# Expert gate product by a seven-product 2x2 block scheme on 16-row groups, with gate and down pieces alternating

**Trace summary.** The page is one execution under the profiler, slowest core; times in us unless marked ns, Lnnn a source line. Parts: engine busy times, 40 slices in busy tenths (PEclk is TensorE's granted clock), DMA queues, the critical chain, the costliest instruction groups (busy, mean ns, idle before and its releaser), DMA issues.

```text
span 1994.6 us, 53556 instructions
## 1 busy us (share of the span) xinstructions
PE 1951.7 (98%) x24626; PEld 1612.3 (81%) x24626; DVE 454.7 (23%) x892; ACT 239.0 (12%) x426; POOL 276.2 (14%) x316
## 2 busy tenths in 40 slices
PE   8999999999987999999999999999999999999997
PEld 5888899999873667777777777887888888888885
DVE  3532431232644111102111111111102111111113
ACT  4332333122330000000000000000000000000001
POOL 3032019000311010101101010110101101010111
PEclk9999999999988999999999999999999999999999
DMA  9244542312368999999999999999999999999996
GB/s 341 84 161 143 175 128 67 102 64 85 111 248 338 416 409 418 408 419 410 419 409 408 419 408 421 410 408 418 409 418 410 419 409 408 419 408 420 410 405 241
DMA packets 149500, 649.51 MB, mean 326 GB/s; under 512 B 9980, under 2 KB 54904, under 8 KB 133064
## 3 DMA queue, kind: packets, MB, share of 16 engines
q1 hardware_dynamic: 134576, 617.71, 77.0%
q0 software_dynamic: 14688, 30.98, 5.3%
q10 hardware_dynamic: 184, 0.06, 0.0%
HBM read 633.45 MB, written 15.38 MB: 325 GB/s over the span
## 4 chain that ended last, share of the span: by engine, by line
PE 66%; DMA 2%; issue 1%; POOL 1%; DVE 0%; POOLq 0%; SPq 0%; ACT 0%; DVEq 0%
PE bank L2049 44%; PE bank L2124 21%; DMA ring<-in_w_exp_down_dram 1%; DMA acc_scratch<-out_rows,idx_scatter 1%; PE bank L2163 0%; DMA y_tile<-acc_scratch 0%; DMA x_g<-h_scratch,idx_all 0%; POOL g_q L741 0%; POOL acc_scratch L754 0%; POOL y_tile L783 0%; DVE hid_t L1587 0%; POOLq L238 0%; SPq L542 0%; POOL x_g L721 0%; POOL out_dram L791 0%
## 5 line engine op out<-in xcount | busy, mean ns | idle before, releaser
L2049 PE MATMUL bank<-ring,xs_t 128*32 128x352 f32 x12288 | 934.2, 461 | 4.7 <-DVE xs_t L1532 4.7
L2049 PEld LDWEIGHTS bank<-ring,xs_t 128*32 128x32 f32 x12288 | 683.2, 110 | 236.2 <-issue 23.9
L2124 PE MATMUL bank<-ring,hid_t 128*32 128x256 f32 x8184 | 461.0, 379 | 0.0
L2124 PEld LDWEIGHTS bank<-ring,hid_t 128*32 128x32 f32 x8184 | 398.7, 110 | 49.4
L1581 DVE TENSOR_TENSOR hid<-silu_g,bank 128x352 f32<-128x352 f32 x96 | 44.3, 517 | 769.6 <-PE bank L2049 769.6
L1096 ACT ACTIVATE silu_g<-bank 128x352 f32<-128x352 f32 x96 | 37.6, 465 | 1304.0 <-PE bank L2049 1304.0
L746 POOL TENSOR_TENSOR small<-kpow 128x2 f32<-128x2 f32 x31 | 14.2, 459 | 1172.2 <-DVE out_rows L1611 1141.1
L1587 DVE STREAM_TRANSPOSE hid_t<-hid 128x352 f32<-128x352 f32 x93 | 69.1, 795 | 354.8 <-PE bank L2124 354.8
L1723 PE MATMUL bank<-act_hi,wt_hi 128*128 128x320 f32 x448 | 138.8, 310 | 0.8 <-DVE rtmp L1390 0.8
L1723 PE MATMUL bank<-act_lo,wt_hi 128*128 128x320 f32 x448 | 138.4, 309 | 0.0
L1723 PE MATMUL bank<-act_hi,wt_lo 128*128 128x320 f32 x448 | 138.4, 309 | 0.0
(11 more groups left out here) (302 smaller groups left out, 1539.1 us busy)
## 6 DMA issues: line engine op xcount, KB each, us to landing
ring<-in_w_exp_gate_dram SPq DMA_DIRECT2D x128, 1408.0 KB, 16.5
ring<-in_w_exp_up_dram SPq DMA_DIRECT2D x128, 1408.0 KB, 16.5
ring<-in_w_exp_down_dram SPq DMA_DIRECT2D x96, 1536.0 KB, 9.3
ring<-in_w_exp_down_dram SPq DMA_DIRECT2D x32, 1024.0 KB, 15.6
raw_t<-in_w_ada_dram SPq DMA_DIRECT2D x16, 1024.0 KB, 5.3
raw_t<-in_w_in_dram SPq DMA_DIRECT2D x14, 1024.0 KB, 5.1
a_raw<-in_w_ada_dram SPq DMA_DIRECT2D x8, 1024.0 KB, 16.0
raw_t<-in_w_branch_gate_dram SPq DMA_DIRECT2D x8, 1024.0 KB, 5.6
```

The costliest lines, as they stand in the source:

```text
L2049: ins = mm(bank[UP_BANK[x] if up else x][c * Q:(c + 1) * Q, 0:FC], xs_t[:, x, k * Q:(k + 1) * Q], w[:, kk, c * FC:(c + 1) * FC], start=k = ...
L2124: ins = mm(bank[6 + x // 2][c * Q:(c + 1) * Q, x % 2 * DC:(x % 2 + 1) * DC], hid_t[:, f, x * Q:(x + 1) * Q], w[:, j, c * DC:(c + 1) * DC], ...
```

**Timings so far.**

| | value |
|---|---|
| measured time, three runs | 1996.13 us median (1995.8 to 1998.24) |
| span of the profiled execution | 1994.6 us |
| granted TensorE clock, mean of the span | 0.991 of full speed |
| TensorE matmul (PE) busy | 1951.7 us, 98% |
| VectorE / ScalarE / GpSimd busy | 454.7 / 239.0 / 276.2 us |
| from 800 to 1950 us: PE busy, clock | 1150.00 of 1150.00 us, 1.00 |
| from 800 to 1950 us: VectorE busy | 170.97 us |
| from 800 to 1950 us: mean busy share of the 16 DMA engines, rate | 1.02, 412 GB/s |
| last looped down pieces on PE | from 1954.63, for 12.74 us |

**Computes.**

```python
def expert_choice_moe(h, w_router, w_gate, w_up, w_down):
    B, L, D = h.shape                                  # D 1024; L 512 (latent) and 128 (context)
    cap = max(1, EC_CAPACITY_FACTOR * L // N_EXPERTS)  # 64 rows and 16 rows of each expert
    aff = jax.nn.softmax(jnp.einsum('bld,de->ble', h, w_router).astype(jnp.float32), axis=-1)
    gate, idx = lax.top_k(jnp.swapaxes(aff, 1, 2), cap)
    xs = jax.vmap(lambda hb, ib: hb[ib])(h, idx)
    hid = jax.nn.silu(jnp.einsum('becd,edf->becf', xs, w_gate)) * jnp.einsum('becd,edf->becf', xs, w_up)
    out = jnp.einsum('becf,efd->becd', hid, w_down) * gate[..., None].astype(h.dtype)   # EXPERT_FF 2816
    return jax.vmap(lambda ob, ib: jnp.zeros((L, D), ob.dtype).at[ib.reshape(-1)].add(ob.reshape(-1, D)))(out, idx)
```

**Patch.** The gate product alone takes another form. The 64 latent rows make four groups of 16, and for each pair of 128-deep slices of the contraction the product of rows, depth and width is written as a 2x2 block product with seven block products in place of eight. The stationary operand is a "unit" of two 16-row groups (32 columns, ten units for each gate piece, the 16 context rows riding in the free halves); the moving operand is 176 wide in place of 352. Six of the ten moving operands are sums or differences of weight blocks, each 128 x 704 values, which VectorE forms for each gate piece in a ring of eight buffers (`sums`); the other four are blocks as they land. ScalarE evicts and VectorE combines the partial results (`combine`) before the SiLU. The padding rows take no part in the gate product. Gate and down pieces alternate on TensorE and in the ring (g0 d0 g1 d1 g2 d2 d3 g3), and the four up pieces follow. SyncE no longer waits for the final reads of the accumulated rows (`s_fin`) before the last four down loads, and GpSimd starts those reads after the last combination (`e_comb`). The end takes two down pieces for all three groups and then the other two group by group.

```diff
@@ -57,14 +57,22 @@
...
-UP_BANK = (5, 3, 4)
+UP_BANK = (5, 6, 7)
+FN = FC // 2
+STEP = (("g", 0), ("d", 0), ("g", 1), ("d", 1), ("g", 2), ("d", 2), ("d", 3), ("g", 3), ("u", 0), ("u", 1), ("u", 2), ("u", 3))
+POS = {piece: t for t, piece in enumerate(STEP)}
+N_SUM, SUM_SLOTS = 6, 8
+SUMS = ((1, 0, 0, 0, -1), (0, 1, 1, 1, -1), (1, 0, 1, 1, 1), (0, 0, 0, 1, 1), (0, 0, 1, 1, 1), (0, 1, 1, 0, 1))
+V2, V1, V4, V3, V5, V6, R11, R12, R22, R21 = range(10)
+SUM_AT = ((2, 0), (2, FN), (3, 0), (3, FN), (4, 0), (4, 0))
+OWN_AT = ((R11, 0, 0, 0, 0), (R22, 0, FN, 1, 1), (R21, 1, 0, 1, 0), (R12, 1, FN, 0, 1))
...
@@ -373,6 +383,24 @@
...
+        sums = at("sums", A + 36864, [P, SUM_SLOTS, 4, FN])
+        own_low = at("own_low", A + 59392, [P, 2, FN])
+        xu_a, xu_b = at("xu_a", 12288 + 8192, [P, KT // 2, 16, Q // 2]), at("xu_b", 98304 + 11264, [P, KT // 2, 4, Q // 2])
+        xs_n = at("xs_n", 171008, [P, NX, KT * Q])
+        v_pair, own_sum, v_back = (at(n, dead + 18816 + 1408 * i, [P, 2, FN]) for i, n in enumerate(("v_pair", "own_sum", "v_back")))
+        v_both = at("v_both", dead + 29184, [P, FN])
+        gate_p = at("gate_p", dead + 30496, [P, FTH, Q // 2])
+        low, high, minus_high = kpow[:, 4:5], kpow[:, 5:6], kpow[:, 6:7]
+
+        def unit(u):
+
+            both = xu_a[:, :, 2 * u:2 * u + 2, :] if u < 8 else xu_b[:, :, 2 * u - 16:2 * u - 14, :]
+            return both.rearrange("p i g t -> p i (g t)")
+
+        def low_and_next_high(u):
+
+            return xu_a[:, :, 2 * u:2 * u + 4:3, :] if u < 8 else xu_b[:, :, 0:4:3, :]
...
@@ -548,10 +578,11 @@
                     if half and t == EARLY - FIRST:
                         for lt in range(NT):
                             sp.wait_ge(s_h2w[lt], 16)
-                    if t < 8:
-                        gate_up(s + t, slot, t // 4, t % 4, e, half, 1 - half)
+                    kind, i = STEP[t]
+                    if kind == "d":
+                        down(s + t, slot, i, e_down, 1 - half)
                     else:
-                        down(s + t, slot, t % 4, e_down, 1 - half)
+                        gate_up(s + t, slot, int(kind == "u"), i, e, half, 1 - half)
...
-            for lt in range(NT):
-                sp.wait_ge(s_fin[lt], 16)
             for i in range(4):
                 down(STEPS * RING - 4 + i, FIRST + i, i, NE - 1, 1)
...
             with pool.Fori(0, NE - 1) as e:
                 expert(e)
+            pool.wait_ge(e_comb, STEPS)
             pool.dma_start(fg_b[:], final_norm_g.rearrange("(a n) -> a n", a=1).to_broadcast([P, D])).then_inc(s_fg, 16)
...
+            def unit_copies(e, src):
+
+                x0, x1 = (src[:, x, :].rearrange("p (i k t) -> p i k t", k=2, t=Q) for x in range(2))
+                own = src[:, 2, :].rearrange("p (i k t) -> p i k t", k=2, t=Q)
+                lo, hi = slice(0, Q // 2), slice(Q // 2, Q)
+                nc.scalar.activation(unit(V1)[:, :, lo], x0[:, :, 0, lo], ACT.Copy)
+                nc.scalar.activation(unit(V1)[:, :, hi], x1[:, :, 1, hi], ACT.Copy, scale=-1.0)
+                nc.scalar.activation(unit(V2)[:, :, lo], x1[:, :, 1, lo], ACT.Copy)
...
+
+            def evictions(r):
+
+                n = 10 * r
+                act.wait_ge(e_used, RING * r + RING + FIRST + POS["g", 3] + 1)
+                act.wait_ge(e_comb, r + 1)
+                act.wait_ge(e_hid, NX * r + NX)
+                nc.scalar.activation(v_both[:], bank[4][:, 0:FN], ACT.Copy).then_inc(e_evict, 1)
+                nc.scalar.activation(own_low[:, 0, :], bank[0][:, FN:FC], ACT.Copy, scale=low).then_inc(e_evict, 1)
+                nc.scalar.activation(own_low[:, 1, :], bank[0][:, 0:FN], ACT.Copy, scale=low).then_inc(e_evict, 1)
+                nc.scalar.activation(v_back[:, 0, :], bank[2][:, FN:FC], ACT.Copy).then_inc(e_evict, 1)
+                nc.scalar.activation(v_back[:, 1, :], bank[2][:, 0:FN], ACT.Copy).then_inc(e_evict, 1)
+                nc.scalar.activation(silu_g[:, 2, :], bank[0][:, 0:FC], ACT.Copy).then_inc(e_evict, 1)
+                act.wait_ge(e_evict, n + 6)
+                act.wait_ge(e_pair, 7 * r + 2)
+                for c in range(4):
+                    rows = slice(c * Q, c * Q + Q // 2)
+                    nc.scalar.activation(silu_g[rows, 2, :], bank[1][rows, 0:FC], ACT.Copy).then_inc(e_evict, 1)
+
+            def silu(r):
+
+                act.wait_ge(e_pair, 7 * r + 6)
+                nc.scalar.activation(silu_g[:, 0:2, :], silu_g[:, 0:2, :], ACT.Silu).then_inc(e_silu, 1)
+                act.wait_ge(e_comb, r + 2)
+                nc.scalar.activation(gate_p[:], gate_p[:], ACT.Silu).then_inc(e_silu, 1)
+
+            def up_copy(r):
+
+                act.wait_ge(e_used, RING * r + RING + FIRST + RING)
+                nc.scalar.activation(silu_g[:, 2, :], bank[UP_BANK[2]][:, 0:FC], ACT.Copy).then_inc(s_up2, 1)
+
+            def even_step(e):
+
+                evictions(2 * e)
+                silu(2 * e)
+                act.wait_ge(s_xn2, e + 1)
+                unit_copies(e, xs_n)
...
+                for j in range(2):
+                    ins = nc.scalar.activation(xs_t[:, 2, :].rearrange("p (k t) -> p k t", t=Q)[:, :, j * Q // 2:(j + 1) * Q // 2],
+                                               half, ACT.Copy)
+                ins.then_inc(e_xt, 2)
+
...
+            for x in range(NX):
+                nc.scalar.activation(silu_g[:, x, :], bank[x][:, 0:FC], ACT.Silu).then_inc(e_silu if x < 2 else e_comb, 1)
+            with act.Fori(0, NE - 1) as e:
+                even_step(e)
+                odd_step(e)
+            evictions(STEPS - 2)
+            silu(STEPS - 2)
+            up_copy(STEPS - 2)
...
@@ -1548,9 +1645,105 @@
             def x_transpose(e):
 
                 dve.wait_ge(e_gath, 16 * NX * e + 32)
+                dve.wait_ge(e_xt, 2 * e)
                 for x in range(NX):
-                    ins = transpose_rows(x)
-                ins.then_inc(e_xt, 2)
+                    ins = transpose_rows(x, xs_n)
+                ins.then_inc(s_xn2, 1)
+                dve.wait_ge(s_xn2, e)
+
+            def unit_sums(src, n):
+
+                x0, x1 = (src[:, x, :].rearrange("p (i k t) -> p i k t", k=2, t=Q) for x in range(2))
+                nc.vector.tensor_tensor(unit(V3), x1[:, :, 0, :], x0[:, :, 0, :], ALU.subtract)
+                nc.vector.tensor_tensor(unit(V4), x0[:, :, 1, :], x1[:, :, 1, :], ALU.subtract)
+                for u, a, b in ((V5, x0[:, :, 0, :], x1[:, :, 1, :]), (R11, x1[:, :, 0, :], x1[:, :, 1, :]),
+                                (R22, x0[:, :, 0, :], x0[:, :, 1, :])):
+                    a, b = (v.rearrange("p i (g t) -> p i g t", g=2) for v in (a, b))
+                    ins = nc.vector.tensor_tensor(low_and_next_high(u), a, b, ALU.add)
+                ins.then_inc(x_dve, n)
+
+            def piece_sums(r, i, first, last):
+
+                slot = (FIRST + POS["g", i]) % RING
+                dve.wait_ge(e_landed[slot], 16 * r + (16 if slot >= FIRST else 32))
+                w = ring[slot][:, 0:2 * FH].rearrange("p (k c n f) -> p k c n f", k=2, c=4, n=2)
+                for j in range(first, last):
+                    k, n, kk, nn, sign = SUMS[j]
+                    nc.vector.tensor_tensor(sums[:, (N_SUM * i + j) % SUM_SLOTS], w[:, k, :, n, :], w[:, kk, :, nn, :],
+                                            ALU.add if sign > 0 else ALU.subtract).then_inc(sums_done, 1)
+
+            def gate_done(r, i):
+
+                dve.wait_ge(e_used, RING * r + RING + FIRST + POS["g", i] + 1)
+
+            def step_sums(r):
+
+                gate_done(r, 0)
+                piece_sums(r, 1, 2, N_SUM)
+                piece_sums(r, 2, 0, 2)
+                gate_done(r, 1)
+                piece_sums(r, 2, 2, N_SUM)
+                piece_sums(r, 3, 0, 2)
+                gate_done(r, 2)
+                piece_sums(r, 3, 2, N_SUM)
+
+            def next_sums(r):
+
+                piece_sums(r, 0, 0, N_SUM)
+
+            def combine(r):
+
+                gate_done(r, 3)
+                n, ev = 7 * r, 10 * r
+                pair = silu_g[:, 0:2, :].rearrange("p x f -> p (x f)")
+                outer = silu_g[:, 0:2, :].rearrange("p x (n f) -> p (x n) f", n=2)[:, 0:4:3, :]
+                inner = pair[:, FN:3 * FN].rearrange("p (n f) -> p n f", n=2)
+
+                def two(b):
+
+                    return b[:, 0:FC].rearrange("p (n f) -> p n f", n=2)
+
+                dve.wait_ge(e_evict, ev + 1)
+                nc.vector.tensor_tensor(v_pair[:], two(bank[3]), v_both[:].unsqueeze(1).to_broadcast([P, 2, FN]), ALU.add)\
+                  .then_inc(e_pair, 1)
+                dve.wait_ge(e_evict, ev + 3)
+                nc.vector.scalar_tensor_tensor(out=own_sum[:], in0=two(bank[1]), scalar=minus_high, in1=own_low[:],
+                                               op0=ALU.mult, op1=ALU.add).then_inc(e_pair, 1)
+                dve.wait_ge(e_evict, ev + 5)
```

(214 more changed lines are left out.)

38 lines of the change are left out of this document (8 added, 30 removed).

**Effect.** New time over old: 0.9984, so close to no change.

The changed kernel takes 1993.32 us (median of 20 runs, 1990.01 to 1996.88) where the kernel before takes 1996.59 us (20 runs, 1994.95 to 1998.44). The ratio is 0.9984, 95% interval 0.9977 to 0.999: faster by 0.16%. The profiled execution spans 1992.1 us, before 1994.6.

A forecast was written before the change was run, and what follows sets the result against it. It took the weight loads, at about 42.8 us a step, to bound the kernel, so that only the ring's lead is gained: 1996 us less 13, plus 4 at the end, about 1987 us, range 1974 to 2010.

The forecast's parts named there:

- the loads allow 42.8 us: Expert stage: the weights need about 42.8 us a step, though TensorE could run at about 41, so only the lead is gained.
- TensorE's saving per step: Gate product in the expert stage: moving columns fall to 5/6, which saves TensorE 2.3 us a step.
- The feared slow case: Gate's 176-column matmuls: at 50 ns each, gate takes 16 us a step and the time is about 2060 us; slower 0.21.
- VectorE's cost: Expert stage: 24 sums of 704 values at 0.89 us, 21 us a step, 33 to 35 with the combination, under the step.
- The stall of 1.5 us: Expert stage: the order of VectorE's work may hold the next down piece by 1.5 us in every second step.
- The lead that can be cashed: Expert stage: the pieces' waiting time in the ring, some 20 us, can be gained in part, 12 to 15 us.
- What must stay between landing and use: Ring of weight pieces: 8 to 11 us must stay, as a landed gate piece first goes through VectorE.
- The end: Kernel end: gives back 3 to 5 us, as final reads start later and share DMA with the last down loads.
- the band within 0.2% of no change: Whole kernel: a time within 0.2% of the kernel before, given a chance of 0.13.

**Why the direction was right and the size was not.**

**The main cause.** The change does what it sets out to do on TensorE: a step falls from 42.64 to 40.38 us. It is worth 0.16% because the weight loads need 42.84 us a step, 413 GB/s with the 16 DMA engines always occupied, and moved at that same rate in the kernel before. With half of each up load left out, the changed kernel kept 40.38 us a step and took 1930.98 us, and the kernel before, cut the same way, took 1995.96. So 65 us of gain is there and the loads hide all but 3 of it. That TensorE was never idle before did not say that it alone was near the limit; the DMA engines were as full, and by the landing times behind by 0.2 us a step. The prediction had this part right: it said that the loads allow 42.8 us and that only the lead can be gained. The Trainium skill says in "HBM Reference", Specifications (TRN2), that a core streaming alone reaches about 425 GB/s, bounded by its 16 DMA engines; the traces here agree in kind, with 413 GB/s at a share of 1.02.

**TensorE's saving per step, forecast 2.3 us: right.** It is 2.26. The matmuls of 176 columns kept the rate of the wider ones: the 48 records of the six sum products took 1.79 us in the chain, 37 ns each, half of the 74 ns of a record of 352 columns (14.20 us for 192), where 36.7 were needed. The feared slow case, 50 ns for each of the short matmuls, did not occur.

**VectorE's cost, forecast 0.89 us for a sum and no limit: right.** A sum took 888 ns. The page "VectorE: DVE Perf Modes" of the Trainium skill, section "The TRN2 errata", has (N+151)/0.96 ns for such an addition; for 704 values an estimate by it is 891 ns, and the trace agrees. VectorE was busy 30.5 us a step (698.41 us in 980), a little under the 33 to 35 forecast. The stall of 1.5 us that was forecast for every second step was not there: with lighter loads TensorE waited 0.6 us for hidden rows in the whole run. In the changed kernel it waits in every second held step, 38.0 us in 12 stops (3.0 us at 1574.4), because a gate piece has only just landed when VectorE needs it for its first sums, and the hidden rows come behind those sums in VectorE's order.

**The lead that can be cashed, forecast 12 to 15 us: too high.** Free steps gain 2.26 us each only until the pieces land just in time; this was so after seven steps, at 930 us. Last pieces of the first and the seventh step, changed kernel, then kernel before:

```profile
673.01 14.23 PE bank L2355 x192
...
915.32 14.20 PE bank L2355 x192
```
```profile
673.89 14.03 PE bank L2124 x260
...
929.77 14.03 PE bank L2124 x260
```

The first step ends 0.7 us sooner (687.2 against 687.9) and the seventh 14.3 (929.5 against 943.8); the other 24 lose 0.2 us each, 4.8 in all, which leaves 9.5, and 0.3 went in a wait before the last down product. It began 9.2 us sooner, at 1957.9 in place of 1967.1. The forecast took 20 us of waiting in the ring and left 8 to 11 of it, which makes 9 to 12, not the 12 to 15 that it wrote: the slip is in this subtraction. What must stay between landing and use was rightly sized, at the upper edge, with a gate piece landed at 1572.1 us and used at 1583.2, 11.1 us.

**The end, forecast to give back 3 to 5 us: too low, 6.7.** From the first matmul of the last down product the kernel took 27.5 us before and 34.2 after. Two things make it up. The reads of the accumulated rows (2.6 MB) start at 1951.3 in place of 1945.5 us, because the change makes them wait for the last combination (the new buffers of the sums lie over the rows' place in SBUF), and they now share full DMA engines with the last down loads: the read that the chain runs through takes 14.8 us to land, against 7.0. VectorE and ScalarE take these rows ahead of the last down product's results, in program order, and TensorE's program waits for a sum over these results; it stands for 5.4 us. Then TensorE's granted clock is 0.50 from 1975.2 to 1979.6 us, where it was 1.00 before the change, and 40 matmuls take 4.49 us in place of 2.37: 2.1 us more. With the final rows cut to an eighth, in their reads, their writes and the work on them, the stop is 0.4 us and the clock stays, and the changed kernel takes 1987.66 us, 27.2 of it behind the start of the last down product: 5.0 and 2.1 less, 7.1, where 7.0 was measured. The same cut in the kernel before gives 1996.48, no change. How the 5.0 us of the stop divide between the late reads and the work on the rows was not measured apart. The page "TensorE: Matmul & The Clock Gate", section "What's actually happening", of the Trainium skill says that throttled is the default state and activity releases it; the trace agrees, with the lower level of 1.2 GHz right behind the 5.4 us of rest.

**The step that failed** is thus the sizing of two terms of the sum: 9.2 gained for 12 to 15, and 6.7 given back for 3 to 5. Net 2.5 us in the profiled executions and 3.3 in the medians, where 9.6 was forecast. The measured 0.16% lies in the band within 0.2% of no change, to which the prediction gave a chance of 0.13. That the time is inside the stated range, 1974 to 2010, says little, for that range also holds the time of no change. The first error is the subtraction above. Behind the second stands a use of the lead that was counted too small: before the change, the final reads and writes, 5.2 MB, ran while TensorE still worked from the ring. Seen from the bytes, a kernel whose DMA engines are full from 650 us to near the end can gain only what they leave unused. Before the change that was little: between 1940 and 1950 us their share was 0.83, and 0.93 in the next 10 us; after it, 1.02 and 1.00, so 1.9 and 0.7 us of DMA time are used that were not. The rows, kernel before and then changed kernel (stretch, its length, busy us and count of PE, PEld, DVE, ACT and POOL, granted clock, DMA share, GB/s):

```profile
1940.00:1950.00 10.00, 10.00 (x142) 8.67 (x136) 0.00 (x0) 2.14 (x4) 3.86 (x7) 1.00 0.83 277
1950.00:1960.00 10.00, 10.00 (x175) 8.59 (x170) 6.31 (x11) 4.89 (x10) 1.76 (x2) 1.00 0.93 353
```
```profile
1940.00:1950.00 10.00, 10.00 (x180) 5.72 (x176) 5.58 (x12) 4.65 (x12) 1.30 (x3) 1.00 1.02 427
1950.00:1960.00 10.00, 9.72 (x144) 4.72 (x140) 3.69 (x6) 1.95 (x3) 6.98 (x11) 1.00 1.00 397
```

The 2.6 us of DMA time and the 2.5 us of shorter span are alike, which fits this reading but is no proof, as the last 20 us are held by waits as well and the engines' share falls to 0.75 from 1970 to 1975 us. How far the end can come down with a better order of the last rows, or with buffers that let them be read earlier, was not tried. Moving the first two sums of the next gate piece behind the hidden rows, which brought TensorE nearer to the loads, gave 1994.44 us, no gain.

**What to carry to other kernels.**

When two resources are both full, work out the period of each and not only of the one that has no gaps: a landing time that creeps up over the stage tells that the loads are the slower. Making the other faster then yields at most the buffered lead, once, and everything that used to run under this lead (final reads, writes, a tail in program order) comes back onto the path. Before a saving in compute, ask whether bytes can be cut or the DMA engines have idle time: here halving a third of the loads was worth 65 us together with the change, and nothing without it.

**What the runs showed of the hardware.**

The time that SyncE spends on issuing a load is no constant. In the kernel before, the issue of an up piece took 373 ns in the middle and 599 at most; in the changed kernel, with more loads waiting, 4028 ns in the middle and up to 10.8 us (columns: min/median/max ns):

```profile
L535 SPq DMA_DIRECT2D ring<-in_w_exp_up_dram x128: 367/373/599, 583.5 to 1910.9; - x128
```
```profile
L565 SPq DMA_DIRECT2D ring<-in_w_exp_up_dram x128: 372/4028/10761, 583.5 to 1915.3; - x128
```

With half up loads (704 KB) it was 333 ns in the middle and 570 at most in the changed kernel. So SyncE appears to be held once enough is outstanding. In the held steps the landing time counted from the issue stays near 27 us, while the issue of an up piece has grown from 0.37 us (640 to 760 us) to 4.9 (1750 to 1880): in a full queue the landing time alone understates how far the loads are behind.

TensorE's busy time hides part of its waiting. In the changed kernel it has 4.9 us to spare in two held steps (85.7 less twice 40.38), and at 1577 us only 3.0 of them are a stop. The rest is in the 72 matmul records behind the stop, which take 5.78 us where the next 72 take 3.88, with a granted clock of 0.50 (1.2 of 2.4 GHz) in 2.5 us of their start:

```profile
1577.40 1.92 PE L2327 MATMUL bank<-ring,hid_t 128*32 128x256 f32 x16 [3.04 <-DVE hid_t L1744]
```
```profile
1577.40 5.78 PE bank L2327 x72
1583.17 1.19 PE bank L2337 x32
...
1586.16 3.88 PE bank L2327 x72
```
```profile
1577.50:1580.00 2.50, 2.50 (x28) 1.20 (x32) 2.44 (x5) 0.00 (x0) 2.16 (x2) 0.50 1.07 453
```

In the loop this costs nothing, for TensorE had the time to spare. After the 5.4 us of rest near the end the same fall to 0.50 cost 2.1 us, at a place where every matmul was on the path to the end. A stop does not always bring it: with the hidden rows formed first, a stop of 2.19 us was followed by 72 records in 4.09 us, and one of 2.21 us by 72 in 5.78 (both from the run with VectorE's order moved):

```profile
1573.92 4.09 PE L2327 MATMUL bank<-ring,hid_t 128*32 128x256 f32 x72 [2.19 <-DVE hid_t L1744]
```
```profile
1659.61 3.00 PE L2327 MATMUL bank<-ring,hid_t 128*32 128x256 f32 x36 [2.21 <-DVE hid_t L1744]
```
